# Tokens of each expert pair formed by one-hot products from the resident rows, instead of a store of normed rows and indirect gathers

**Profiler page.** The page is one execution under the profiler, slowest core; times in us unless marked ns, Lnnn a source line. Parts: engine busy times, 40 slices in busy tenths (PEclk is TensorE's granted clock), DMA queues, the critical chain, the costliest instruction groups (busy, mean ns, idle before and its releaser), DMA issues.

```text
span 1771.8 us, 20475 instructions
## 1 busy us (share of the span) xinstructions
PE 1695.8 (96%) x8703; PEld 1264.7 (71%) x8703; DVE 859.2 (48%) x1068; ACT 645.9 (36%) x771; POOL 54.8 (3%) x82
## 2 busy tenths in 40 slices
PE   8999999988797879999999999999999999999998
PEld 7987733333333337888898888888888899888886
DVE  6876511111010116554677655465555787655554
ACT  5554211110111115443435444344443544444442
POOL 2000000000000000000000000000000000000000
PEclk9999999999999999999999999999999999999999
DMA  9736999999999995555643555545555754446551
GB/s 352 222 128 245 357 419 419 419 420 420 420 420 420 420 415 212 183 189 190 221 165 122 178 190 187 192 176 194 190 190 186 245 188 163 169 167 218 179 188 45
DMA packets 66785, 444.00 MB, mean 251 GB/s; under 512 B 9546, under 2 KB 9918, under 8 KB 15488
## 3 DMA queue, kind: packets, MB, share of 16 engines
q1 hardware_dynamic: 59744, 425.18, 63.1%
q0 software_dynamic: 6592, 16.65, 3.2%
q10 hardware_dynamic: 352, 0.81, 0.1%
HBM read 444.31 MB, written 4.19 MB: 253 GB/s over the span
## 4 chain that ended last, share of the span: by engine, by line
PE 78%; DMA 16%; DVE 3%; ACT 1%; issue 1%; POOL 0%; SPq 0%; POOLq 0%; DVEq 0%; ACTq 0%
PE PS L528 21%; PE PS L530 21%; PE PS L529 21%; PE PS L1703 6%; DMA ring<-in_wt 5%; DMA pa<-in_wt 3%; DMA pb<-in_wt 3%; DMA pwl<-in_wt 3%; PE PS L1716 2%; DMA pg<-in_wt 1%; PE PS L2298 1%; PE PS L567 1%; DVE wl L506 1%; PE PS L1726 1%; PE PS L2824 1%
## 5 line engine op out<-in xcount | busy, mean ns | idle before, releaser
L506 DVE TENSOR_TENSOR wl<-ring,wh 128x2048 fp32r<-128x2048 f32 (+1 forms) x207 | 470.2, 2274 | 283.8 <-ACT wh L497 283.6
L497 ACT ACTIVATE wh<-ring 128x2048 fp32r<-128x2048 f32 (+1 forms) x207 | 393.5, 1902 | 272.8 <-PE PS L530 272.8
L528 PE MATMUL PS<-wh,XTh 128*128 128x512 f32 x952 | 379.0, 398 | 2.9 <-DVE wl L522 2.3
L530 PE MATMUL PS<-wh,XTl 128*128 128x512 f32 x952 | 372.4, 391 | 0.0
L529 PE MATMUL PS<-wl,XTh 128*128 128x512 f32 x952 | 372.1, 391 | 0.0
L528 PEld LDWEIGHTS PS<-wh,XTh 128*128 128x128 f32 x952 | 179.3, 188 | 40.1 <-issue 3.3
L530 PEld LDWEIGHTS PS<-wh,XTl 128*128 128x128 f32 x952 | 179.2, 188 | 38.2
L529 PEld LDWEIGHTS PS<-wl,XTh 128*128 128x128 f32 x952 | 179.5, 189 | 35.3 <-issue 0.2
L1933 DVE SCALAR_TENSOR_TENSOR yl<-PS,gseat,yh 128x512 fp32r<-128x512 f32 x32 | 24.0, 751 | 246.0 <-ACT yh L2028 246.0
L528 PE MATMUL PS<-wh,hTh 128*128 128x512 f32 x352 | 137.8, 391 | 0.0
L528 PE MATMUL PS<-XTh,wh 128*128 128x256 f32 (+2 forms) x480 | 137.2, 286 | 0.1
(11 more groups left out here) (467 smaller groups left out, 2152.7 us busy)
## 6 DMA issues: line engine op xcount, KB each, us to landing
ring<-in_wt SPq DMA_DIRECT2D x257, 1024.0 KB, 4.9
pwh<-in_wt SPq DMA_DIRECT2D x22, 1024.0 KB, 26.8
pwl<-in_wt SPq DMA_DIRECT2D x22, 1024.0 KB, 27.0
pa<-in_wt SPq DMA_DIRECT2D x11, 1024.0 KB, 27.4
pe<-in_wt SPq DMA_DIRECT2D x11, 1024.0 KB, 28.3
pf<-in_wt SPq DMA_DIRECT2D x11, 1024.0 KB, 27.5
pb<-in_wt SPq DMA_DIRECT2D x11, 1024.0 KB, 27.4
pc<-in_wt SPq DMA_DIRECT2D x11, 1024.0 KB, 26.9
```

Source lines behind the costliest of these rows:

```text
L497: s.activation(k.pieces(i)[0], k.raw(i), ACT.Copy).then_inc(*k.w_hi.up(i))
L506: v.tensor_tensor(l, k.raw(i), h.bitcast(F32), ALU.subtract).then_inc(*k.w_lo.up(i))
L528: pe.matmul(o, lhsT=left[0], rhs=right[0], start=first, stop=False)
L530: return pe.matmul(o, lhsT=left[1], rhs=right[0], start=False, stop=final)
```

**Starting point.**

- median of 3 runs: 1776.91 us (1774.64 to 1777.43)
- the profiled execution, its own time: 1773.72 us
- its span in the profile: 1771.8 us
- TensorE busy (PE): 1695.8 us, 96%
- VectorE busy (DVE): 859.2 us, 48%
- ScalarE busy (ACT): 645.9 us, 36%
- read from HBM: 444.31 MB, 253 GB/s over the span
- chain that ended last: PE 78%, DMA 16%, DVE 3%

**Reference program.**

```python
x = x + hierarchical_moe(rms_norm(x, norm_ffn), ...)

# in hierarchical_moe: xt = the 256 normed rows
g_sel = argmax(group logits)               # 1 of 4 groups
top_v, top_i = top_k(logits of its 8 experts, 2)
gates = softmax(top_v) * g_w               # 2 experts for each row
# per expert e of 32, on the rows xb sent to it:
hb = silu(xb @ w_g[e]) * (xb @ w_u[e])     # 1024 -> 512
y  = hb @ w_d[e]                           # 512 -> 1024
out[token] += y * gate
```

**Modification.** Pairs 1 to 15 get their tokens as pair 0 does: VectorE builds a one-hot matrix `H` for each pair (`tokens_out`), and TensorE multiplies `X` itself by it (`tokens_in`). The norm's factors are applied elsewhere: the gain by column at the copies from PSUM to `xgT`, the row's factor (gathered into `rseat`) at the SiLU and at the product with the up projection. `xsm`, its store, the gathers and `xg` are gone from the path taken. The slot and gate products stand behind the first gate product of pair 0. The residual is put in PSUM before the first pair.

```diff
 # moe_tensor
-    warm(pe, k, k.ones, k.upper[:, 0, 0:128], 3, 12)
+    pe.wait_ge(*k.cross.v.at("xx1.1"))
+    for t, nn in ((1, 0), (1, 1), (0, 1), (0, 0)):
...
+        pe.matmul(bank(4 + 2 * t + nn), lhsT=k.ident, rhs=k.X[:, t, 512 * nn:512 * nn + 512], start=True, stop=False)
...
+    tokens_in(pe, k, 0)
+
+def tokens_in(pe, k, j):
+    m, H = k.moe, k.H0 if j == 0 else k.H
+    for t in T:
+        pe.wait_ge(*m.v.at(f"H{j}.{t}"))
     for q in T:
         for x in range(4):
             o = 128 * (4 * q + x)
             for t in T:
-                mm = pe.matmul(bank(6 + q, 128, 128 * x), lhsT=k.xsm[:, t, o:o + 128], rhs=k.H[:, t, :], start=t == 0,
+                mm = pe.matmul(k.bank(2 + q, 128, 128 * x), lhsT=k.X[:, t, o:o + 128], rhs=H[:, t, :], start=t == 0,
                                stop=t == 1)
...
+def seats_tensor(pe, k):
     pe.wait_ge(*m.v.at("Rk"))
     for q in range(4):
         mm = pe.matmul(k.bank(2, 16), lhsT=k.Rk[:, q, :], rhs=k.odp[:, q, :], start=q == 0, stop=q == 3)
...
     for q in range(4):
-        mm = pe.matmul(k.bank(3, 16), lhsT=k.Rk[:, q, :].bitcast(F32), rhs=k.odg[:, q, :], start=q == 0, stop=q == 3)
+        mm = pe.matmul(k.bank(3, 32), lhsT=k.Rk[:, q, :].bitcast(F32), rhs=k.odg[:, q, :], start=q == 0, stop=q == 3)
 # experts_tensor
-    def turn_x(j):
-        pe.wait_ge(*k.d[f"xg{j % 2}"].at(j))
-        for q in T:
-            for x in range(4):
-                o = 128 * (4 * q + x)
-                mm = pe.transpose(bank(seat_bank(j, q), 128, 128 * x), k.xg[:, o:o + 128], k.ident)
...
         pe.wait_ge(*m.v.at(f"xc{j}.1g"))
+        if j == 0:
+            seats_tensor(pe, k)
         wide_part("gate", j, 1, 0)
...
-        if j == 10:
-            residual()
         if j < 15:
             if j == 0:
                 pe.wait_ge(*m.v.at("gseat"))
-            turn_x(j + 1)
+            tokens_in(pe, k, j + 1)
         wide_part("up", j, 1, 1)
 # VectorE and ScalarE
-        for nn in T:
-            enter_gain(v, k, k.moe, t, nn, c.v.at(f"xx{t}.{nn}"), k.d["gn"].at("gn"), k.gffn, k.xsm)
-    s.activation(seats_of(k, j, 0), k.bank(seat_bank(j, 0)), ACT.Copy).then_inc(*k.moe.s.up(f"xc{j}.0g"))
+    for x in range(4):
+        one = s.activation(k.xgT[j % 2][:, x, :], k.bank(2, 128, 128 * x), ACT.Copy, scale=k.col("ffn", x))
+    one.then_inc(*k.moe.s.up(f"xc{j}.0g"))
-    v.tensor_copy(seats_of(k, j, 1), k.bank(seat_bank(j, 1))).then_inc(*k.moe.v.up(f"xc{j}.1g"))
+    v.tensor_tensor(k.xgT[j % 2][:, 4:8, :], k.bank(3).rearrange("p (k i) -> p k i", k=4),
+                    wide(k.col("ffn", 4, 4), 4, 128), ALU.mult).then_inc(*k.moe.v.up(f"xc{j}.1g"))
+def tokens_out(v, k, j):
+    if j > 1:
+        v.wait_ge(*m.pe.at(f"xt{j - 1}.1g"))
+    for t in T:
+        v.tensor_scalar(k.H[:, t, :], k.Rk[:, t, :].bitcast(F32), k.o12p[:, t, j:j + 1], None, ALU.mult)...
+    for t in T:
+        v.scalar_tensor_tensor(k.H[:, t, :], k.Rk[:, 2 + t, :].bitcast(F32), k.o12p[:, 2 + t, j:j + 1], k.H[:, t, :],
+                               ALU.mult, ALU.add)...
-        v.tensor_tensor(k.hr_, k.sg, bank(1), ALU.mult).then_inc(*m.v.up(f"pr{j}"))
+        v.scalar_tensor_tensor(k.hr_, bank(1), k.rseat[:, j:j + 1], k.sg, ALU.mult, ALU.mult).then_inc(*m.v.up(f"pr{j}"))
-        s.activation(k.sg, bank(0), ACT.Silu).then_inc(*m.s.up(f"si{j}"))
+        s.activation(k.sg, bank(0), ACT.Silu, scale=k.rseat[:, j:j + 1]).then_inc(*m.s.up(f"si{j}"))
 # GpSimd
-    g.dma_start(k.xn_d.rearrange("(t p) n -> p t n", p=128), k.xsm).then_inc(*k.d["xn"].up("xn"))
-    g.memset(k.xg, 0.0).then_inc(*m.g.up("xz"))
-    gather(g, k, 1)
-    for j in range(1, 15):
-        g.wait_ge(*m.pe.at(f"xt{j}.1g"))
-        gather(g, k, j + 1)
```

More of the change, by code:

```diff
@@ L229 @@
 LANDINGS = ("ident", "cst", "rows", "x0", "x1", "rel", "ones", "mem", "b", "toep", "sel", "gmix", "gmem", "ga", "gl", "gc", "late", "gf", "gn", "gcn", "wr", "xn", "zero", "bt", "ki",
-            "wsp", "bsp", "bcol", "bv", "gain", "out", "out2", "w0", "half0", "half1", "pa", "pb", "pc", "pd", "pe", "pf", "pg", "xh", "xl", "wh0", "wl0", "wh1", "wl1", "wh2", "wl2", "w1", "w2", "w3", "w4", "xg0", "xg1",
+            "wsp", "bsp", "bcol", "bv", "gain", "out", "out2", "w0", "half0", "half1", "pa", "pb", "pc", "pd", "pe", "pf", "pg", "xh", "xl", "wh0", "wl0", "wh1", "wl1", "wh2", "wl2", "w1", "w2", "w3", "w4",
             "rest_xg", "rest_w", "rest_yd", "rest_yy")
@@ L352, in __init__ @@
         self.xgT = (here("xgT0", 6144, 8, 128), here("xgT1", 7168, 8, 128))
-        self.Rk, self.H = here("Rk", 7168, 4, 128, dtype=F32R), here("H", 7680, 2, 128)
-        self.odp, self.odg = here("odp", 7936, 4, 16, dtype=F32R), here("odg", 8000, 4, 16)
-        self.o12p = here("o12p", 8064, 4, 16)
+        self.Rk, self.H = at("Rk", 4136, 4, 128, dtype=F32R), at("H", 4648, 2, 128)
+        self.rest_Rk, self.H0 = here("rest_Rk", 7168, 4, 128, dtype=F32R), here("H0", 7680, 2, 128)
+        self.odp, self.odg = here("odp", 7936, 4, 16, dtype=F32R), here("odg", 8000, 4, 32)
+        self.o12p = here("o12p", 20512, 4, 16)
         self.wk = here("wk", 20512, 4, 2, 32)
         self.ints, self.tok = here("ints", 20776, 72, dtype=I32), here("tok", 20848, 16)
-        self.gseat = here("gseat", 20864, 16)
-        self.gix, self.most = self.ints[:, 0:16], self.ints[:, 64:65]
+        self.gseat = here("gseat", 20864, 32)
+        self.rseat, self.most = self.gseat[:, 16:32], self.ints[:, 64:65]
         self.upper_r = at("upper_r", 4136, 2, 256, dtype=F32R)
         self.xcol = at("xcol", 15912, 8, 256)
-        self.xg = at("xg", 4136, 1024)
         self.yr = here("yr", 2048, 2, 1024)
@@ L1579, in first_gpsimd @@
         g.tensor_tensor(q4, q4, k.mhalf[:, 0:4], ALU.pow).then_inc(*m.g.up(f"hr{t}"))
-    g.wait_ge(*k.w_used.at(k.at["in"] + 15))
-    g.dma_start(k.gffn, a["norm_ffn"].broadcast_to([128, 1024])).then_inc(*k.d["gn"].up("gn"))
     enter_gpsimd(g, k, c)
@@ L1629, in moe_tensor @@
               start=True, stop=False)
-    warm(pe, k, k.ones, k.upper[:, 0, 0:128], 3, 12)
+    pe.wait_ge(*k.cross.v.at("xx1.1"))
+    for t, nn in ((1, 0), (1, 1), (0, 1), (0, 0)):
+        if (t, nn) == (0, 1):
+            pe.wait_ge(*m.v.at("rt0"))
+        if (t, nn) == (0, 0):
+            pe.wait_ge(*m.v.at("rt1"))
+        pe.matmul(bank(4 + 2 * t + nn), lhsT=k.ident, rhs=k.X[:, t, 512 * nn:512 * nn + 512], start=True, stop=False)
     pe.wait_ge(*m.s.at("upper"))
@@ L1640, in moe_tensor @@
     warm(pe, k, k.ones, k.upper[:, 0, 0:128], 3, 6)
+    tokens_in(pe, k, 0)
+def tokens_in(pe, k, j):
+    m, H = k.moe, k.H0 if j == 0 else k.H
     for t in T:
-        pe.wait_ge(*m.s.at(f"xn{t}"))
-        pe.wait_ge(*m.v.at(f"H{t}"))
+        pe.wait_ge(*m.v.at(f"H{j}.{t}"))
     for q in T:
@@ L1648, in moe_tensor @@
             for t in T:
-                mm = pe.matmul(bank(6 + q, 128, 128 * x), lhsT=k.xsm[:, t, o:o + 128], rhs=k.H[:, t, :], start=t == 0,
+                mm = pe.matmul(k.bank(2 + q, 128, 128 * x), lhsT=k.X[:, t, o:o + 128], rhs=H[:, t, :], start=t == 0,
                                stop=t == 1)
-        mm.then_inc(*m.pe.up(f"xt0.{q}g"))
+        mm.then_inc(*m.pe.up(f"xt{j}.{q}g"))
+def seats_tensor(pe, k):
+    m = k.moe
     pe.wait_ge(*m.v.at("Rk"))
+    pe.wait_ge(*m.v.at("odp"))
     for q in range(4):
@@ L1655, in moe_tensor @@
     mm.then_inc(*m.pe.up("slots"))
+    pe.wait_ge(*m.v.at("odr1"))
     pe.wait_ge(*m.v.at("odg"))
     for q in range(4):
-        mm = pe.matmul(k.bank(3, 16), lhsT=k.Rk[:, q, :].bitcast(F32), rhs=k.odg[:, q, :], start=q == 0, stop=q == 3)
+        mm = pe.matmul(k.bank(3, 32), lhsT=k.Rk[:, q, :].bitcast(F32), rhs=k.odg[:, q, :], start=q == 0, stop=q == 3)
     mm.then_inc(*m.pe.up("gates"))
@@ L1666, in slots_tensor @@
     for q in range(4):
-        mm = pe.matmul(out, lhsT=k.Rk[:, q, :], rhs=od[:, q], start=q == 0, stop=q == 3)
+        mm = pe.matmul(out, lhsT=k.rest_Rk[:, q, :], rhs=od[:, q], start=q == 0, stop=q == 3)
     mm.then_inc(*m.pe.up(p + "slots"))
-def seat_bank(j, q):
-    return 6 + q if j == 0 else 2 + q
 def experts_tensor(pe, k):
     m, bank = k.moe, k.bank
-    def turn_x(j):
-        pe.wait_ge(*k.d[f"xg{j % 2}"].at(j))
-        for q in T:
-            for x in range(4):
-                o = 128 * (4 * q + x)
-                mm = pe.transpose(bank(seat_bank(j, q), 128, 128 * x), k.xg[:, o:o + 128], k.ident)
-            mm.then_inc(*m.pe.up(f"xt{j}.{q}g"))
     def turn_h(j):
@@ L1726, in combine @@
                 mm = pe.matmul(bank(4 + 2 * t + nn), lhsT=k.PT[j % 2][:, 128 * t:128 * t + 128],
-                               rhs=k.y[x][:, 512 * nn:512 * nn + 512], start=(j, x) == (0, 0), stop=(j, x) == (15, 1))
+                               rhs=k.y[x][:, 512 * nn:512 * nn + 512], start=False, stop=(j, x) == (15, 1))
                 if (j, x) == (15, 1):
@@ L1731, in combine @@
             mm.then_inc(*m.pe.up(f"c{j}"))
[L1733 to L1738, removed]
     for j in PAIRS:
```

(96 more changed lines are left out.)

**Effect.** The kernel now needs 0.69% less time.

The kernel after takes 1764.20 us (median of 5 runs, 1761.94 to 1766.01) against 1776.59 us before (5 runs, 1773.19 to 1777.43): ratio 0.9931, 95% interval 0.9920 to 0.9941, so 12.4 us or 0.7% faster. The forecast was 1772.0 us with a range from 1768.0 to 1775.5. The direction came true; the change was two and a half times the 4.9 us that were forecast (from the 1776.91 us known then), and lies outside the range. The profiled executions took 1773.72 and 1763.66 us, with spans of 1771.8 and 1761.9 us: 9.9 us between the two traces.

The account below looks back on a forecast made before the run. The prediction took DMA to bound the expert stage: 4.7 us (gathers) + 1.2 (earlier start) - 1.5 (starved DMA) = 4.4 us, plus a little for gather overhead, giving 1772.0 us, range 1768.0 to 1775.5.

Parts of the forecast that it names:

- The DMA engines set the pace, and what counts is bytes and the first free buffer.: Expert stage: DMA sets the pace at 420 GB/s; only fewer bytes or an earlier freed first weight buffer shorten it.
- 1.97 MB, or 4.7 us at 420 GB/s: Expert stage: dropping the fifteen gathers, some 480 rows of 4 KB, saves 4.7 us of DMA time.
- A little for the gathers' own overhead: Expert stage: a small unsized gain, beyond the bytes, from no longer running the gathers.
- The store of the normed rows counts for nothing: Before the first expert product: dropping the 1 MB store gains nothing, as DMA idles there for want of free buffers.
- Earlier start: 1.2 us: Pair 0: slot and gate products leave the chain between its tokens and first expert product, saving 1.2 us.
- Some 1.5 us: Pair 0: added token products and moved slot products starve DMA, an estimated loss of 1.5 us.
- 2.7 us more TensorE time for each pair still fits: Later pairs: sixteen full products replace eight transposes, 2.7 us more TensorE, hidden behind 30 us of DMA per pair.
- The way to a slower kernel: First three or four pairs: TensorE frees buffers too slowly, DMA idles 2.7 us each, time 1780; slower given 0.04.
- the two small terms: Around pair 0: the 1.2 us gain from an earlier start and the 1.5 us loss from starved DMA.
- the one that remained: Expert stage: the gathers' bytes, a gain of 4.7 us.

**Why the prediction was right in its direction and wrong in its size.**

The main cause of the measured 12.4 us is the end of the fifteen gathers. With the gathers alone taken out of the kernel before, it took 1765.14 us against 1775.17 in the same round, 9.8 us less by the ratio of the runs (6.7 to 12.8). The last weight part that TensorE waits for, in pair 15's up projection, was then in use at 634.79 us, against 634.77 in the kernel after and 644.11 before. All the other parts of the change together moved that point by 0.02 us.

- **The DMA engines set the pace, and what counts is bytes and the first free buffer.** The first half held: 420 GB/s and a share of 1.01 from 400 to 500 us, before and after. But it is the slowest of the sixteen engines that sets the pace, and bytes do not tell which that is; neither does the share, a mean of all sixteen.
- **"1.97 MB, or 4.7 us at 420 GB/s" for the gathers.** This is the step that failed: the term was worth 8.9 us, the difference between 428.77 and 419.89 us from the first load that an expert product sets free to the last weight part waited for, with and without gathers. The 1.97 MB were about right (462 rows of 4 KB, 1.89 MB), but a division by the rate of all sixteen engines takes them as spread evenly. The seats are filled from partition 0 and from partition 64 upwards, every expert has at least 5 rows with these inputs, and two runs with chosen lists fit a block of four partitions that belongs to one engine, the same in every gather. The Trainium skill, page "DMA: Bandwidth & Descriptors", section "The descriptor swizzle", states such blocks for plain transfers. By this dealing the engines of partitions 0 to 3 and 64 to 67 carried 4 rows in each of 15 gathers, 60 rows of 0.161 us, 9.7 us, while the mean was 28.9 rows, 4.6 us. That is an estimate; with its 60 empty seats such an engine comes to 10.3 us, 1.4 us more than the 8.9 measured, and this difference stays open. Each weight part is cut over all sixteen engines and waits for the slowest: its sixteen completion marks lay 1.5 us apart at 224 us and 11.2 us apart at 644 us. With 480 rows spread evenly over the engines the marks stayed within 3.6 us and the stage took 5.5 us more than without gathers; with 480 rows in 32 neighbouring partitions they lay 11.8 us apart and it took 9.6 us more.
- **"A little for the gathers' own overhead".** There is some: the empty seats are 91 packets of 4 bytes on each engine in the mean (1458 over sixteen), 0.9 us by 0.0095 us each. It is the smaller part of what was missed.
- **The store of the normed rows counts for nothing.** Nothing speaks against it: without the gathers but with the store the last weight part was in use at the same time as in the kernel after. It ran ahead of the stretch of low DMA share (210 to 220 us) from which this was argued: its packets began from 203.8 to 210.6 us. It was not tried alone.
- **"Earlier start: 1.2 us".** The first gate product began 2.05 us earlier (209.64 against 211.69), but in the time nothing of it shows: with the slot and gate products put back in front the new kernel took 1763.57 us against 1764.20. The first load set free was then issued 1.4 us later (214.62 against 213.25), and the last weight part was in use 1.3 us later. The products were moved, not removed, and of their lead the mean of the marks kept 1.3 us up to the sixth load and 0.6 us from the seventh on.
- **"Some 1.5 us" of starved DMA in pair 0.** The place was right, the size too large: it was 0.5 us. The DMA share is 0.98 and 0.99 in the two stretches from 220 to 240 us, against 1.01 in both without gathers, which is 0.5 us of 20. More was lost later: from the first load set free to the last weight part the kernel after takes 421.52 us, the one before without gathers 419.89, so 1.6 us more. Of these, 0.5 us lie in the wider spread of the last part's marks (4.1 against 3.6 us); for the remaining 0.6 us no cause is shown.
- **2.7 us more TensorE time for each pair still fits.** It held, with less room than it seems: TensorE is busy for all 100 us between 400 and 500 us, DMA still runs at 420 GB/s, and the first wait of the chain of work for a weight part moved from the load issued at 338.13 us to the one at 515.54. Until then TensorE was working off parts loaded ahead. The way to a slower kernel, DMA idle in several pairs for want of free buffers, did not come about: from 400 us on the share is 1.01, and it misses little in the first pairs.

So the two small terms nearly cancelled, as forecast, but with other sizes than forecast, which is partly luck; and the one that remained had been put at half its size. Of the 12.4 us between the medians the traces show 9.9; the runs of one kernel differ by 4 us, and the profiled execution of before is among its faster ones, so the other 2.5 us are not given a cause.

**What to carry to other kernels.**

Price a small transfer that shares the DMA engines with a saturated stream by the engine that it loads most, not by its bytes over the whole rate: look at which partitions it fills, and compare the first and the last of a large part's completion marks over the run. Gathers whose valid rows always fill the lowest partitions cost 8.9 us here, for 1.89 MB that make 4.5 us at 420 GB/s, and the lag added up from one gather to the next, as the stream never paused. A product moved from ahead of the first use of a buffer to ahead of the second frees only the first buffers earlier; here that was worth nothing in the time. And work that hides behind a stream uses up the lead of what was loaded ahead: look at when the first wait for the stream comes, not only at the stream's rate.

**What the runs showed of the hardware.**

- Which partitions an indirect gather fills decides which DMA engines it loads. With 32 neighbouring partitions the sixteen marks of a later part fell into two groups of eight, 11.8 us from first to last after fifteen gathers; with every fourth partition and as many rows they lay within 3.5 us. Blocks of four partitions for one engine, the same in every gather, fit both.
- The engines did not level out by themselves while the queue was full: before, the spread of the marks grew from 1.5 to 11.2 us in 420 us. This fits engines that each work off their own share of every part, without waiting for the others.
- A seat whose index is out of bounds is not free: it is a packet of 4 bytes that takes 0.0095 us, against 0.161 us for a row of 4 KB.
